# MLA: the last unit's value tiles and key sums placed between the first pair's score blocks

### What does this kernel compute?

```python
def mla_shared_kv(h, w_kv_a, kv_a_norm, w_kv_b, k_nope_norm, k_rope_norm, cos, sin):
    ...
    kv = (c_kv @ w_kv_b).reshape(bsz, seq, N_HEADS, QK_NOPE_DIM + V_DIM)
    k_nope = rms_norm_2(kv[..., :QK_NOPE_DIM], k_nope_norm)
    v = kv[..., QK_NOPE_DIM:]
    ...

def causal_block_attention(q, k, v):
    ...
        s = jnp.einsum('bhqd,bhkd->bhqk', q_blk, k).astype(jnp.float32) * scale
        query_pos = blk_idx * Q_BLOCK + jnp.arange(Q_BLOCK)
        s = jnp.where(key_pos[None, :] <= query_pos[:, None], s, NEG_INF)
        p = jax.nn.softmax(s, axis=-1).astype(v.dtype)
        return jnp.einsum('bhqk,bhkd->bhqd', p, v)
```

### What was edited?

The two value tiles of the last unit (tiles 26 and 27) and the last two sums of squares leave the front part. The first pair's scores wait for 14 scaled tiles (those that they read) and for the copies out of the tiles up to 25; the sum of tile 19 stands ahead of them, the sum of tile 20 and the first value tile (bank 5) behind block 0, the second value tile (bank 6) behind blocks 1 and 2. VectorE copies the two value tiles out behind its maxima of the first pair. ScalarE splits the second unit of `wo` behind the exponentials of the first pair, and not ahead of them. The helper `evict` is moved and given the two other banks.

```diff
--- before.py
+++ after.py
@@ -1124,14 +1124,17 @@
                 pe.wait_ge(rope_in, 16 * ROPE_DMAS)
                 stats(2)
 
+                def key_sum(m):
+                    pe.wait_ge(hn_sq, m + 1)
+                    if m >= 2:
+                        pe.wait_ge(hn_root, m - 1)
+                    pe.matmul(ps[:, 2 + m % 2, :], mlac[:, 1 if is_rope(m) else 0, :], sq[:, m % 2, :],
+                              start=True, stop=True).then_inc(hn_sum, 1)
+
                 def behind(n):
                     m = sum_after(n)
                     if m is not None:
-                        pe.wait_ge(hn_sq, m + 1)
-                        if m >= 2:
-                            pe.wait_ge(hn_root, m - 1)
-                        pe.matmul(ps[:, 2 + m % 2, :], mlac[:, 1 if is_rope(m) else 0, :], sq[:, m % 2, :],
-                                  start=True, stop=True).then_inc(hn_sum, 1)
+                        key_sum(m)
                     m = rot_after(n)
                     if m is not None:
                         pe.wait_ge(hn_scaled, m + 1)
@@ -1156,23 +1159,29 @@
                         tile(u, u, 2, ps[:, (t0 + i) % 2, :], (ck_hi, ck_lo), w0=2 * i,
                              v=(ml_done, KD + 3) if n == i == 0 else None).then_inc(part_done, 1)
                         behind(12 + 4 * n + i)
-                    for half in range(2):
-                        t = t0 + 2 + half
-                        bank_free(t)
-                        for c in range(2):
-                            out = ps[:, t % 2, 256 * c:256 * c + 256]
-                            for k in range(2):
-                                for m, (w, o) in enumerate(((w_hi, ck_hi), (w_hi, ck_lo), (w_lo, ck_hi))):
-                                    v_w = w[:, u % 2, 4 + 2 * k:6 + 2 * k, :].rearrange("p a n -> p (a n)")
-                                    mm = pe.matmul(out, o[:, k, cs(2 * half + c)], v_w,
-                                                   start=k == 0 and m == 0, stop=k == 1 and m == 2)
-                        mm.then_inc(w_used if half else part_done, 1)
-                        behind(14 + 4 * n + half)
-
-            def attention():
-                pe.wait_ge(hn_scaled, 21)
+                    if n < 3:
+                        for half in range(2):
+                            t = t0 + 2 + half
+                            bank_free(t)
+                            key_values(n, half, t % 2)
+                            behind(14 + 4 * n + half)
+                key_sum(19)
+                attention(key_sum, key_values)
+
+            def key_values(n, half, bank):
+                u = U0["kvb"] + n
+                for c in range(2):
+                    out = ps[:, bank, 256 * c:256 * c + 256]
+                    for k in range(2):
+                        for m, (w, o) in enumerate(((w_hi, ck_hi), (w_hi, ck_lo), (w_lo, ck_hi))):
+                            v_w = w[:, u % 2, 4 + 2 * k:6 + 2 * k, :].rearrange("p a n -> p (a n)")
+                            mm = pe.matmul(out, o[:, k, cs(2 * half + c)], v_w, start=k == 0 and m == 0, stop=k == 1 and m == 2)
+                mm.then_inc(w_used if half else part_done, 1)
+
+            def attention(key_sum, key_values):
+                pe.wait_ge(hn_scaled, 14)
                 pe.wait_ge(hn_done, 5)
-                pe.wait_ge(acc_free, T0["wo"] + CREDIT)
+                pe.wait_ge(acc_free, T0["kvb"] + 14 + CREDIT)
                 pe.wait_ge(exact_done, 3)
 
                 def scores(p, *parts):
@@ -1216,13 +1225,22 @@
                     if b == 0:
                         mm.then_inc(at_o, 1)
 
-                scores(0, 0, 1, 2, 3)
+                scores(0, 0)
+                key_sum(20)
+                key_values(3, 0, 5)
+                pe.wait_ge(hn_scaled, 20)
+                scores(0, 1, 2)
+                key_values(3, 1, 6)
+                pe.wait_ge(hn_scaled, 21)
+                scores(0, 3)
                 for p in range(MH // 2):
                     more = p + 1 < MH // 2
                     if more:
                         scores(p + 1, 0)
                     if p:
                         output(p - 1, 0)
+                    else:
+                        pe.wait_ge(acc_free, T0["wo"] + CREDIT)
                     transposed(p, 0)
                     transposed(p, 1)
                     if more:
@@ -1241,7 +1259,6 @@
                 output(MH // 2 - 1, 0)
 
             def mla_out():
-                attention()
                 plain("wo", KD, xs=(o_hi, o_lo), v=(ol_done, 0), sums=1, hold=1)
 
             for step in (mix, delta_rule, stick_breaking, lambda: plain("sc", 12), merge, wout, ffn1, s5, glu,
@@ -1925,8 +1942,6 @@
                 hi(u, u, 0)
 
             def mla_out():
-                next_unit("wo")
-
                 def exps(p, n):
                     tb = TB[n]
                     for hh in range(2):
@@ -1947,6 +1962,7 @@
 
                 for n in range(4):
                     exps(0, n)
+                next_unit("wo")
                 for p in range(MH // 2):
                     more = p + 1 < MH // 2
                     if p:
@@ -2719,25 +2735,6 @@
                     low(ck_raw[:, n, :], ck_hi[:, n, :], ck_lo[:, n, :], 3 + n)
                 dve.wait_ge(trig_done, 2)
 
...
                 def scale(m):
                     tile = norm_tile(m)
                     col = 1 if is_rope(m) and m else 3 if m == 0 else 0 if m <= 12 else 2
@@ -2752,7 +2749,7 @@
                     dve.tensor_tensor(norm_tile(m), norm_tile(m), rs[:, :], ALU.add).then_inc(hn_done, 1)
 
                 for n in range(29):
-                    if n < 28:
+                    if n < 26:
                         evict(n)
                     m = sum_after(n - 1)
                     if m is not None:
@@ -2761,6 +2758,26 @@
                     if m is not None:
                         turned(m)
 
+            def evict(n):
+                if n < 12:
+                    u, t, last = U0["qb"] + n // 3, T0["qb"] + n, n % 3 == 2
+                    part = 16 + 2 * (n // 3) + n % 3 + 1
+                else:
+                    i = n - 12
+                    u, t, last, part = U0["kvb"] + i // 4, T0["kvb"] + i, i % 4 == 3, 24 + 3 * (i // 4) + i % 4 + 1
+                bank = t % 2 if n < 26 else n - 21
+                if last:
+                    dve.wait_ge(*u_done(u))
+                else:
+                    dve.wait_ge(part_done, part)
+                if slot_tile(n) is not None:
+                    ins = dve.tensor_copy(norm_tile(slot_tile(n)), ps[:, bank, :])
+                else:
+                    c, h = 2 * (i % 4 - 2), 4 * (i // 4)
+                    ins = dve.tensor_copy(v_t[:, c:c + 2, h:h + 4, :],
+                                          ps[:, bank, :].rearrange("p (c h n) -> p c h n", c=2, h=4))
+                ins.then_inc(acc_free, 1)
+
             def mla_out():
                 def maxima(p, n):
                     for hh in range(2):
@@ -2782,10 +2799,14 @@
 
                 for p in range(MH // 2):
                     maxima(p, 0)
+                    if p == 0:
+                        evict(26)
                     if p > 1:
                         low(p - 2)
                     maxima(p, 1)
                     maxima(p, 2)
+                    if p == 0:
+                        evict(27)
                     shares(p, 0)
                     maxima(p, 3)
                     shares(p, 1)
```

More of the change, by code:

```diff
@@ L2720, in mla_front @@
                 dve.wait_ge(trig_done, 2)
[L2722 to L2739, removed]
                 def scale(m):
```

### What did one profiled run look like?

One profiled execution on the slowest core, in us unless ns is written; L12 is line 12 of the kernel. 1 busy time (PEld: TensorE's weight loads), 2 busy tenths in 40 slices (PEclk: granted clock), 3 DMA queues, 4 the chain that ended last, 5 costly groups with the idle time before them and its releaser, 6 DMA issues. The chain is left out here.

```text
span 2359.4 us, 31619 instructions
## 1 busy us (share of the span) xinstructions
PE 2255.2 (96%) x11865; PEld 1737.5 (74%) x11865; DVE 942.2 (40%) x1346; ACT 784.8 (33%) x1213; POOL 974.4 (41%) x505
## 2 busy tenths in 40 slices
PE   6999889999989999998989999999999999999999
PEld 3688668788757788776767788887766457888887
DVE  3475343222237636962453233332245443333300
ACT  4341462222233222222143322222365453222211
POOL 3321454545426534643214455553343003555543
PEclk9999999999999999999999999999998899999999
DMA  3220212333213333533742323332221002332322
GB/s 113 74 83 15 63 37 76 93 98 95 84 61 104 102 113 115 154 114 134 219 148 89 90 95 97 98 99 96 72 90 54 1 1 80 98 98 93 108 95 88
DMA packets 69560, 214.60 MB, mean 91 GB/s; under 512 B 15560, under 2 KB 22600, under 8 KB 67424
## 3 DMA queue, kind: packets, MB, share of 16 engines
q1 hardware_dynamic: 60816, 197.40, 26.4%
q10 hardware_dynamic: 8656, 15.98, 1.9%
HBM read 196.31 MB, written 18.87 MB: 91 GB/s over the span
## 5 line engine op out<-in xcount | busy, mean ns | idle before, releaser
L1257 POOL TENSOR_TENSOR w_lo<-w_raw,w_hi 128x1024 fp32r<-128x1024 f32 (+2 forms) x299 | 763.5, 2554 | 1110.8 <-ACT w_hi L1420 1110.7
L625 PE MATMUL ps<-h_hi,w_hi 128*128 128x512 f32 x1536 | 614.3, 400 | 46.5 <-DVE h_lo L2005 16.5
L1420 ACT ACTIVATE w_hi<-w_raw 128x1024 fp32r<-128x1024 f32 (+2 forms) x299 | 329.8, 1104 | 918.5 <-PE ps L625 880.8
L625 PE MATMUL ps<-h_hi,w_lo 128*128 128x512 f32 x1536 | 601.6, 392 | 0.0
L625 PE MATMUL ps<-h_lo,w_hi 128*128 128x512 f32 x1536 | 601.4, 392 | 0.0
L625 PEld LDWEIGHTS ps<-h_hi,w_hi 128*128 128x128 f32 x1536 | 290.3, 189 | 140.3 <-issue 46.5
L625 PEld LDWEIGHTS ps<-h_hi,w_lo 128*128 128x128 f32 x1536 | 290.3, 189 | 61.7
L625 PEld LDWEIGHTS ps<-h_lo,w_hi 128*128 128x128 f32 x1536 | 290.7, 189 | 60.9 <-issue 3.1
L625 PE MATMUL ps<-e_hi,w_hi 128*128 128x512 f32 x352 | 140.6, 399 | 1.6 <-POOL w_lo L1257 1.6
L625 PE MATMUL ps<-e_hi,w_lo 128*128 128x512 f32 x352 | 140.4, 399 | 0.0
L625 PE MATMUL ps<-e_lo,w_hi 128*128 128x512 f32 x352 | 138.8, 394 | 0.0
(11 more groups left out here) (429 smaller groups left out, 3186.1 us busy)
## 6 DMA issues: line engine op xcount, KB each, us to landing
w_raw<-in_w SPq DMA_DIRECT2D x267, 512.0 KB, 3.6
w_raw<-in_w SPq DMA_DIRECT2D x32, 704.0 KB, 4.2
w_raw<-in_w SPq DMA_DIRECT2D x12, 768.0 KB, 4.4
scratch_l<-stage ACTq DMA_DIRECT2D x16, 256.0 KB, 2.3
scratch_c<-p_buf ACTq DMA_DIRECT2D x8, 512.0 KB, 3.1
l_all<-scratch_l SPq DMA_DIRECT2D x4, 1024.0 KB, 6.2
c_pow<-scratch_c SPq DMA_DIRECT2D x4, 1024.0 KB, 7.3
toep<-scratch_t SPq DMA_DIRECT2D x4, 1024.0 KB, 8.1
```

Of the source, the lines that this page charges most:

```text
L625: mm = pe.matmul(out, w[:, slot, w0 + k, 0:m], o[:, k0 + k, :], start=first and k == 0 and n == 0, stop=last and k == k_n - 1 and n == 2)
L1257: pool.tensor_tensor(w_lo[:, slot, 0:k_n, :], w_raw[:, slot, 0:k_n, :], w_hi[:, slot, 0:k_n, :], ALU.subtract).then_inc(lo_done, 1)
L1420: act.activation(w_hi[:, slot, 0:k_n, :], w_raw[:, slot, 0:k_n, :], ACT.Copy).then_inc(hi_done, 1)
```

### How long did it take before?

| | |
|---|---|
| time, median of 3 runs | 2362.03 us (2359.61 to 2363.41) |
| the profiled execution's own time | 2361.22 us |
| its span in the profile | 2359.4 us |
| TensorE (PE) busy | 2255.2 us, 96% |
| GpSimd (POOL) busy | 974.4 us, 41% |
| VectorE (DVE) busy | 942.2 us, 40% |
| ScalarE (ACT) busy | 784.8 us, 33% |

### What was predicted before the run?

The prediction took TensorE to set the end, with the granted clock as the larger item; 2.2 + 6.6 + 7.8 - 0.9 = 15.7 us gained gives 2346 us, with 2342 to 2361 us as the range.

### What happened to the run time?

New time over old: 0.9957, so close to no change.

The changed kernel takes 2352.01 us (median of 6 runs, 2348.66 to 2355.94) against 2362.47 us (6 runs, 2359.61 to 2364.13). The ratio is 0.9957, with a 95% interval of 0.9943 to 0.9970: faster by 7 to 13.5 us. The profiled execution took 2348.66 us; its span is 2346.9 us.

The account below looks back on a forecast made before the run.

Parts of the forecast that it names:

- the idle stretch: TensorE idle ahead of the first pair's scores until the last key tile is scaled; removing it gains 2.2 us.
- The sum: At the attention's start, 2.2 + 6.6 + 7.8 - 0.9 = 15.7 us gained, which gives 2346 us.
- the first pair's scores at the full clock: From 1813.0 to 1827.5 us these scores take 14.5 us; at the full clock 7.9 us, 6.6 us less.
- the round behind them: The first round, up to the third pair's scores, took 21.3 us; a later one takes 13.5 us, so 7.8 us gained.
- new waits: Small waits ahead of the first sum and score block stay and take about 0.9 us off the gain.
- ScalarE and VectorE keep up: In the attention neither engine holds TensorE; the moved weight split of 1 us falls behind the first exponentials.
- The low clock comes of the idle stretch together with the scores behind it: At the attention's start, idle stretch plus thin scores bring the clock to 0.51; a widest block costs 2.08, later 1.13 us.
- A gap ahead of full-width products leaves the clock up: Near 2000 us a gap of about 2.1 us followed by full-width products leaves the clock at 1.00.
- The clock will hold: In the first pair's scores, with value tiles among them and no idle stretch, the clock was expected to hold.
- The way to the other side: Few-row scores pull the clock down by themselves; only the idle stretch is gained, about 2360 us; chance within 0.2%: 0.27.
- All shifts by the same amount behind the attention: Behind the attention, all work was to come earlier by the amount gained, together 15.7 us.

Follow-up runs that it names:

- the changed kernel with the longer wait: The changed kernel, but the first pair's first score block waits until 20 tiles are scaled, not 14; 2349.13 us, ratio 0.9946 (0.9929 to 0.9963).

### Why was the prediction right, and where it was not?

The main cause of the gain is TensorE's granted clock. In the trace before it is at 0.5, the 1.2 GHz level, for 34.1 us from the start of the attention on; in the first trace of the changed kernel it is at 1.00, 2.4 GHz, there. The stretch from the last key tile to the third pair's scores shrank from 42.95 to 26.03 us. Of these 16.9 us about 1.7 us are the idle stretch itself (2.2 us less 0.5 us of small waits that are left) and about 15.2 us are the clock. That is a comparison of two executions; the medians are 10.5 us apart, since not every execution has the long spell, before or after.

- **The sum.** Predicted was 15.7 us: 2.2 for the idle stretch, 6.6 for the first pair's scores at the full clock, 7.8 for the round behind them, less 0.9 of new waits. In the trace these were 2.2, 6.2 (14.5 to 8.3 us), 8.9 (21.3 to 12.4 us) and 0.5: 16.8 us. The terms were near, for an execution in which the clock holds; that of the round was 1.1 us too small, since at the full clock the first round takes 12.4 us and not the 13.5 us of a later one, from which it was worked out.
- **ScalarE and VectorE keep up.** Right: of the waits of TensorE in the whole attention only 0.6 us near its end is left, which was there before.
- **The low clock comes of the idle stretch together with the scores behind it.** Wrong in its first half. With the idle stretch filled by two products the order as before took 2359.52 us against 2360.41 us: no difference that can be measured, and the clock fell 6.6 us later all the same. With the stretch of 2.23 us kept and full-width products set among the first pair's scores, the traced clock stayed at 1.00 and the median was 2353.62 us with 3.5 us more work. So the idle stretch is neither needed for the fall nor enough for it. What the traces with a long spell have in common is a run of score products that use 64 or 32 of the 128 rows, with no full-width product between. That this run is the cause is argued and not shown, for one trace of the changed kernel has it too and keeps the clock. The changed kernel with two full-width products added between the first and the second pair's scores speaks for it: the granted clock averaged over the execution was 0.984 to 0.987 in all eleven runs, and 0.978 to 0.982 in the five long ones of the changed kernel.
- **A gap ahead of full-width products leaves the clock up.** The prediction read this from one gap of some 2 us near 2000 us, and concluded that gap and thin scores must come together. It was the chance of one trace: behind the same gap of 2.12 us the clock fell in six of eight traces. But it was back after 3.4 us. What stands behind a gap thus goes with how long the clock stays down, not with whether it falls.
- **The clock will hold.** This is the step that failed, and part of why the median came out 6 us above 2346 us; the traced execution, which has no long spell, was still 2.7 us above it. It was taken as a yes, where it is a chance. In the second trace of the changed kernel, with no wait over 0.15 us, it fell 12.4 us into the scores, where the last block of the first pair's scores and the first of the second pair's stand next to each other, and stayed at half for 20.5 us, which cost 9.1 us. Of 12 runs of the changed kernel 5 took 2353 us or more; of 47 runs of the kernel before, 40 did. The way to the other side named the mechanism, scores that pull the clock down by themselves, but treated it as a rival to the forecast, when some executions of the same kernel go that way and some do not. A set with fewer long executions can also come out below 2346 us: the second six runs of the changed kernel had a median of 2344.40 us.
- **All shifts by the same amount behind the attention.** Not quite: of the 16.9 us the span shows 12.5 us. Two spells of 3.4 us at half clock, near 1897 us in the attention and near 1989 us behind it, gave back 3.1 us, and 1.2 us was lost ahead of the change. The kernel before with full-width products added has both as well, so they are not the change's own.

What the change gains is thus two things. The larger: the long spell at half clock is missing in about half of the executions (by their times and mean clock), and in the one trace of the changed kernel that has it, it lasts 20.5 us and not 34.1 us. The smaller: the idle stretch of some 2 us is gone in all. The lowest time of each, 2344.8 us before in 47 runs and 2343.2 us after in 12, differ by 1.6 us, about the idle stretch alone. How much of the gain is the split wait and how much the place of the value tiles is not settled: with the value tiles ahead of the scores and the wait split the kernel took 2354.90 us, ratio 0.9978 (0.9956 to 1.0001), beside 0.9930 (0.9913 to 0.9946) for the full change on the same chip. These two intervals do not overlap, which speaks for the place; but the full change alone gave 0.9957 (0.9943 to 0.9970) in the set before, and that overlaps.

The Trainium skill, "TensorE: Matmul & The Clock Gate", section "Why this matters for your kernels", says to keep idle gaps out from between bursts of matmuls, since a gap, longer than those here, brings the low clock. The traces here show it with shorter ones: behind 2.23 us of idle time the clock fell twice (before, and in the changed kernel with the longer wait) and did not fall once, and behind 2.12 us it fell in six of eight. They also show the low clock with no gap at all. The same page, section "What's actually happening", says that the monitor runs freely and that one kernel therefore shows different warm-ups from run to run; the two traces of the changed kernel, 1.00 and 0.51 from 1818 to 1838 us with the same instructions, fit it, though they differ in mid-kernel and no run here shows why.

### What carries over to other kernels?

Where products with few rows follow each other without a break, the busy share of TensorE says nothing of the clock: look at the granted clock of the stretch, and try to spread full-width work that has to be done anyway among the thin products. Filling an idle stretch ahead of them gained nothing here. And a forecast that hangs on the clock needs more than one execution of before: the chance that it falls belongs in the sum, as cost times share.

### What did the runs show of the hardware?

- The clock fell from 1.00 to 0.5 in the middle of back-to-back products without any idle time (at 1818.2 us in the changed kernel, at 1818.9 us with the value tiles ahead), where TensorE had done mostly products of 64 and 32 rows.
- Once down it stayed so while TensorE was busy without a break: 20.5, 23.9 and 34.1 us. It rose in each of them among the transposes and outputs that close a round, and in one kernel within the first full-width value tile, 6.8 us after the fall.
- Behind an idle gap of 2.12 us ahead of full-width products it fell in six of eight traces, 1.1 to 1.3 us after the gap, and was back after 3.4 us.
- At half clock the stretch does not take twice as long: 20.5 us at half clock cost 9.1 us. The widest block takes 2.08 us against 1.13 us.
- Added work need not make the kernel slower: with 3.5 us of products that nobody reads the median was 2353.6 us against 2360.4 us, though the interval of the ratio, 0.9965 to 1.0001, just reaches no change.
